# A column sum by eight router matmuls, placed after the second output projection, and 30 small matmuls in place of 5

## The edit

`sw` moves from behind `wo` 4 to behind `wo` 1 and from bank 3 to bank 5. The reduction over the channel tiles is no longer done by VectorE: TensorE adds the eight tiles of `swk` up in PSUM, with eight matmuls in place of one. `rtk` 0 then waits until `sw` has been read, since bank 5 is one of those that it writes. `swr` is gone, and what lies behind it in memory moves by 128 bytes. In `dec`, the five matmuls with a 3-D operand become five for each of the six chunks, of 8 columns each (16 for the last of five), into the same places.

```diff
     for d in range(8):
-        t += [("wo", d)] + ([("sw",)] if d == 4 else []) + ([("rtk", d - 2)] if d > 1 else [])
+        t += [("wo", d)] + ([("sw",)] if d == 1 else []) + ([("rtk", d - 2)] if d > 1 else [])
...
         elif k == "sw":
-            b = 3
+            b = 5
...
-    swr = at("swr", m0, [P, NE]); m0 += 128
...
             elif k0 == "dec":
                 b = claim(pe, s)
                 pe.wait_ge(dta_ready, 1)
-                sums = bk(b)[:, 0:288].rearrange("p (c n) -> p c n", n=48)
-                for col, (m, r0, r1) in zip((0, 8, 16, 24, 32), ((C_LE, 0, 8), (C_GE, 8, 16), (C_GT, 0, 8),
-                                                                 (C_LT, 8, 16), (C_ONE, 0, 16))):
-                    ins = mm(sums[:, :, col:col + r1 - r0], CT[:, m:m + P], dta[:, :, r0:r1], True, True)
+                for c in range(6):
+                    o = c * 48
+                    for col, (m, r0, r1) in zip((0, 8, 16, 24, 32), ((C_LE, 0, 8), (C_GE, 8, 16), (C_GT, 0, 8),
+                                                                     (C_LT, 8, 16), (C_ONE, 0, 16))):
+                        ins = mm(bk(b)[:, o + col:o + col + r1 - r0], CT[:, m:m + P], dta[:, c, r0:r1], True, True)
                 ins.then_inc(full[b], 1)
...
                 pe.wait_ge(swk_ready, 1)
-                mm(bk(b)[:, 0:NE], CT[:, C_ONE:C_ONE + P], swr[:, :], True, True).then_inc(full[b], 1)
+                for k in range(KD):
+                    ins = mm(bk(b)[:, 0:NE], CT[:, C_ONE:C_ONE + P], swk[:, k, :], k == 0, k == KD - 1)
+                ins.then_inc(full[b], 1)
             elif k0 == "rtk":
                 k = s[1]
                 b = claim(pe, ("rt",)) if k == 0 else plan[("rt",)][0]
                 if k == 0:
                     pe.wait_ge(wr_in, 16)
+                    job_read(pe, ("sw",))
...
-                    link(TT(swk[:, :, :], WR[:, :, :], hb(mods[:, 24:32, 0], NE), ALU.mult))
-                    V_.tensor_reduce(swr[:, :], swk[:, :, :].rearrange("p k n -> p n k"), AX.X, ALU.add).then_inc(*t(swk_ready))
+                    TT(swk[:, :, :], WR[:, :, :], hb(mods[:, 24:32, 0], NE), ALU.mult).then_inc(*t(swk_ready))
                     t.settle()
```

## What the kernel has to compute

```python
# state-space branch: decays from cumulative sums of dt * a within chunks of 128 positions
a_cs = jnp.cumsum((dt * a).reshape(b, nc, SSM_CHUNK, h), axis=2)
decay_to_end = jnp.exp(a_cs[:, :, -1:] - a_cs)
...
x = x + mod[2][:, None] * y                       # y holds the output projection w_o
h2 = _modulate(_rmsnorm(x, norm2_w[layer]), mod[3][:, None], mod[4][:, None])
...
scores = jax.nn.sigmoid((t @ w_router).astype(jnp.float32))     # t is h2
```

## Where the time went without the edit

| | us |
|---|---|
| median of 3 runs | 1238.36 (1235.49 to 1241.09) |
| the profiled execution | 1238.36 |
| its span | 1236.5 |
| TensorE busy in it | 1120.7 (91%) |
| VectorE busy in it | 562.1 (45%) |
| ScalarE busy in it | 312.0 (25%) |

### One profiled run, no edit

The page is one execution under the profiler, slowest core; times in us unless marked ns, Lnnn a source line. Parts: engine busy times, 40 slices in busy tenths (PEclk is TensorE's granted clock), DMA queues, the critical chain, the costliest instruction groups (busy, mean ns, idle before and its releaser), DMA issues.

```text
span 1236.5 us, 15883 instructions
## 1 busy us (share of the span) xinstructions
PE 1120.7 (91%) x5636; PEld 706.2 (57%) x5636; DVE 562.1 (45%) x986; ACT 312.0 (25%) x518; POOL 125.7 (10%) x178
## 2 busy tenths in 40 slices
PE   3699999988999999999999998999999999977782
PEld 0598878876666677777778787533333333322221
DVE  2768567643676677765554445512111111211115
ACT  2643222232433443332253333100000000000003
POOL 0000000000112001012000100022222211211110
PEclk8699999989999999999999998899999999999996
DMA  9223635440021111121222375899999999999965
GB/s 389 115 103 136 238 136 197 177 153 1 27 77 52 48 55 52 52 68 52 81 74 102 111 324 203 342 406 390 420 428 422 419 425 405 426 427 426 424 264 210
DMA packets 39572, 273.85 MB, mean 221 GB/s; under 512 B 7274, under 2 KB 7786, under 8 KB 27616
## 3 DMA queue, kind: packets, MB, share of 16 engines
q1 hardware_dynamic: 33920, 264.89, 53.4%
q0 software_dynamic: 5600, 8.26, 1.8%
HBM read 269.86 MB, written 13.37 MB: 229 GB/s over the span
## 4 chain that ended last, share of the span: by engine, by line
PE 73%; DMA 11%; DVE 9%; ACT 3%; issue 2%; SPq 1%; DVEq 0%; ACTq 0%; POOL 0%; POOLq 0%
PE psum L671 69%; DMA ering<-in_wb 8%; DMA hcx<-in_ctxT 2%; DVE amx L1632 2%; DVE sc L1621 1%; PE psum L687 1%; PE psum L937 1%; DVE ring_lo L1386 1%; DMA xr<-token_rows,idx 1%; PE psum L709 1%; DVE ytmp L1386 1%; ACT ring_hi L1107 1%; DVE amx L1633 0%; ACT E L1107 0%; ACT Hx L1107 0%
## 5 line engine op out<-in xcount | busy, mean ns | idle before, releaser
L671 PE MATMUL psum<-ering,xs 128*64 128x512 f32 x1056 | 237.3, 600 | 27.9 <-DMA ering<-in_wb 14.8
L671 PE MATMUL psum<-Hhi,ring_hi 128*128 128x512 f32 x472 | 191.5, 406 | 2.0 <-DVE ring_lo L1386 2.0
L671 PE MATMUL psum<-Hlo,ring_hi 128*128 128x512 f32 x472 | 185.2, 392 | 0.0
L671 PE MATMUL psum<-Hhi,ring_lo 128*128 128x512 f32 x472 | 183.9, 390 | 0.0
L671 PEld LDWEIGHTS psum<-ering,xs 128*64 128x64 f32 x1056 | 72.7, 137 | 169.6 <-issue 132.4
L1386 DVE TENSOR_TENSOR ring_lo<-ring,ring_hi 128x1024 fp32r<-128x1024 f32 x83 | 102.8, 1239 | 107.5 <-ACT ring_hi L1107 106.1
L1386 DVE TENSOR_TENSOR sg<-sg,psum 128x256 f32<-128x256 f32 x66 | 27.8, 421 | 260.6 <-ACT sg L1107 259.4
L671 PE MATMUL psum<-ering,at 128*64 128x512 f32 x528 | 119.4, 597 | 0.7 <-DVE ysb L1386 0.7
L1107 ACT ACTIVATE ring_hi<-ring 128x1024 fp32r<-128x1024 f32 x83 | 88.0, 1060 | 63.3 <-PE psum L671 52.4
L671 PEld LDWEIGHTS psum<-Hhi,ring_hi 128*128 128x128 f32 x472 | 88.7, 188 | 26.4 <-issue 8.0
L671 PEld LDWEIGHTS psum<-Hlo,ring_hi 128*128 128x128 f32 x472 | 88.7, 188 | 20.1 <-issue 2.6
(11 more groups left out here) (325 smaller groups left out, 1507.9 us busy)
## 6 DMA issues: line engine op xcount, KB each, us to landing
ering<-in_w SPq DMA_DIRECT2D x28, 2048.0 KB, 16.3
ering<-in_wb SPq DMA_DIRECT2D x28, 2048.0 KB, 19.8
ering<-in_wa SPq DMA_DIRECT2D x28, 2048.0 KB, 15.6
ring<-in_stream SPq DMA_DIRECT2D x87, 512.0 KB, 4.1
ada_ring<-in_stream SPq DMA_DIRECT2D x32, 512.0 KB, 3.3
ada<-in_adaw SPq DMA_DIRECT2D x4, 2048.0 KB, 17.6
gat<-expert_rows SPq DMA_DIRECT2D x4, 1024.0 KB, 8.1
Hx<-in_xT SPq DMA_DIRECT2D x1, 2048.0 KB, 16.7
```

The source lines that it names most:

```text
L671: return nc.tensor.matmul(out, lhsT, rhs, start=start, stop=stop)
```

## Measured

New time over old: 1.0154, so slower.

| | before | after |
|---|---|---|
| median, us | 1239.72 (4 runs, 1235.49 to 1242.61) | 1258.29 (4 runs, 1254.75 to 1260.20) |
| profiled execution, us | 1238.36 | 1261.96 |
| its span, us | 1236.5 | 1260.1 |

Ratio 1.0154, 95% interval 1.0133 to 1.0176: the change makes the kernel 18.6 us slower; 1256 was predicted, +17.9. The profiled execution after lies above its median, so its difference (23.6 us) is larger than that of the medians; what lies outside the two changed places is told apart under "The rest".

The account below looks back on a forecast made before the run. TensorE was taken to bound the changed stages, its delay passing into the DMA-bound expert stage. `dec` +5.6, `sw` +6.3 and clock +6 us on 1238.4 gave 1256 us, range 1248 to 1261.

Parts of the forecast that it names:

- The price of a short pair: TensorE in `dec` and `sw`: each weight load and matmul of few columns costs 0.111 us, whatever its columns.
- The wait: TensorE at `sw`'s new place, ahead of `wo` 2, stalls for VectorE's `swk`: +4.7 us.
- One fall of the clock in each place: TensorE drops to 1.2 GHz once in `dec` and once at `sw`: 3 us each, +6 us.
- the upper bound that I gave: Most that one clock fall could cost, a stretch as long as 46.0 to 56.1 us full of work: 5.1 us.
- up to 9 us: Sign in the profile after: `dec` as x60 takes 6.7 us or, with a clock fall, up to 9 us.
- 3.9 us of sparse work: Time of short pairs on TensorE before the clock fell at 759.3 us; both new sparse stretches were to outlast it.
- Passing on: A delay of the chain through `wo` and the routing moves the whole expert stage later, one for one.
- Nothing new is late: Behind `dec`, its evacuation and a weight-tile split on ScalarE and VectorE have 5.5 us of slack.
- `rtk` 0's new wait is free: VectorE copies `sw` while `wo` 2 runs for 5.6 us, so waiting for that read costs nothing.
- the removed reduction is worth nothing: VectorE's dropped 0.62 us reduction for `sw` lay beside TensorE's work, so no gain.
- Sum: Whole kernel: 5.6 for `dec`, 6.3 for `sw` and 6 for the clock make +17.9 us.
- the likeliest case: Clock falls in both `dec` and `sw`, chance 0.52, 1253 to 1260 us.

Follow-up runs that it names:

- dec_spread: Kernel before with the 30 matmuls of `dec` in six blocks of five between the query tiles and the next tile; ratio 1.0058, +8.0 us.
- swk_early: As sw_only, but VectorE computes `swk` in the step `wo` 0 and not `wo` 1; ratio 1.0023, +2.7 us against the kernel before.
- sw_only: Kernel after with the old five-matmul `dec`, so only the edit of `sw`; ratio 1.0077, +11.1 us against the kernel before.
- place_only: Kernel before with `sw` behind `wo` 1 in bank 5, keeping VectorE's reduction and the single matmul; ratio 1.0063, +8.5 us.
- dec_only: Kernel before with only the new 30-matmul loop in `dec`; ratio 1.0093, +11.2 us.
- dec_half: Kernel before with `dec` as 15 matmuls (30 pairs) of two chunks each; ratio 1.0054, +5.4 us.
- eight_wo4: As sw_only, but the eight `sw` matmuls stand at the old place behind `wo` 4 in bank 3; ratio 1.0005, +1.7 us against the kernel before.
- gate_early: Kernel before with the first gate tile (24 matmuls) moved between the second and third transposes of the state-space inputs; ratio 0.9973, -2.0 us.
- swk_first: As sw_only, but in step `wo` 1 VectorE writes `swk` ahead of the memsets and `dg`; ratio 1.0052, +5.4 us against the kernel before.

## Afterwards

### Why the prediction was right, and where a step of it was off

- *The price of a short pair* (0.111 us by the pair, not by the columns): right. dec_spread shows 5.6 us for 50 pairs, swk_early 1.7 us for 16.
- *The wait* (+4.7 us): 4.4 us in the profile after (4.25 of it recorded as a wait, against 3.7 in sw_only). The tile was in at 730.10, as the chain shows, and ScalarE began at 730.96. swk_early and place_only show that the wait, and not the matmuls, makes most of the cost of the move.
- *One fall of the clock in each place* (3 us each): both came. That at `sw` cost 3.2 us; I had put a part of it into the stall, but it came as the stall ended (735.7), so nearly all of it lay under work. **That at `dec` was mis-sized: 4.8 us, where I had put 3.** It lasted 10.2 us with work in all of it, close to the upper bound that I gave (5.1 us), and 7.2 us of it were still short pairs. `dec` itself took 10.1 us (159.25 - 149.17), outside the "up to 9 us" that I had named as its sign. I had also taken 3.9 us of sparse work as what the fall needs: it came after 2.8 us (after), 3.2 (dec_only) and 3.3 (dec_half). The 3.9 us were one case and no threshold; and eight_wo4's 24 pairs in 2.6 us, and the router's blocks of 8 pairs between two projections, went without a fall.
- *Passing on*: right in the main. The routing gives 1.5 us back, which I had not counted, and the expert stage, which starts 22.1 and ends 23.1 us later in the profile, is 1.0 us longer.
- *Nothing new is late, `rtk` 0's new wait is free, the removed reduction is worth nothing*: right as far as the runs can tell; no such wait shows in the profile, and eight_wo4, which has no reduction, is not told from the kernel before.
- *Sum*: +17.9 predicted, +18.6 measured. In the profile the two places add up to 19.6 us; the surplus at `dec` (1.8 us) is larger than the gap between forecast and median, and the wait was 0.3 us shorter than forecast. That the two numbers lie within 0.7 us of each other is partly luck, since the medians are uncertain by 2 to 3 us. The span given for the likeliest case (1253 to 1260) is also narrower than its own bounds: 1238.4 + 11.9 - 1.5 + 2 x 1.7 = 1252.2, and 1238.4 + 11.9 + 1.5 + 2 x 5.1 = 1262.0.

### What to carry to other kernels

Before moving a small step ahead on the engine that bounds the stage, look up when its operand is ready there: the wait costs its length and, at TensorE, the clock behind it too, as here for waits of 2.8 to 4.5 us. Small matmuls (8 to 48 columns here) cost by number, not by columns, so a strided operand that does in 5 what 30 would do is worth keeping; if there must be many, put them in short blocks between dense ones. Dense work that is ready can fill a gap of a few microseconds; gate_early gained 2 to 3 us by it.

### What the runs showed of the hardware that was not expected

The same instructions met the clock in different ways. Up to `wo`, sw_only has the instructions of the kernel before. From 555 to 570 us both are at the same steps, sw_only 0.8 us later, and TensorE is busy for 13.33 us in both; but it gets 62 matmul instructions done in one and 53 in the other. The granted clock was 1.00 in the kernel before and 0.77 in sw_only (down from 559 to 566 us, behind 16 short pairs and a wait of 1.7 us that the kernel before has too). Busy time by stretch, the kernel before and sw_only:
```profile
555.00:570.00 15.00, 13.33 (x62) 10.17 (x62) 6.87 (x13) 2.70 (x4) 1.04 (x1) 1.00 0.03 4
```
```profile
555.00:570.00 15.00, 13.33 (x53) 10.47 (x52) 4.37 (x10) 1.13 (x2) 0.24 (x1) 0.77 0.00 1
```
This one cost sw_only 2.9 us, and the longer stretch between 285 and 299 us in the kernel after 3.3 us. That is as much as a single edit of this study, so one profile doesn't tell an edit of that size. The profiled executions of sw_only, place_only, swk_first and gate_early all have a fall at this place, and each is the slowest of its group. What decides whether such a fall comes is not shown.

The Trainium skill (TensorE: Matmul & The Clock Gate, HAM oscillation — how this bites in real kernels) names idle gaps as what takes TensorE back to half rate. The trace agrees for place_only, where the clock fell while TensorE only waited:
```profile
726.00:727.00 1.00, 0.00 (x0) 0.00 (x0) 0.93 (x3) 0.00 (x0) 0.00 (x0) 0.77 0.00 0
```
`dec` after shows a fall with TensorE issuing short pairs without a gap: it is busy for all of the 1.00 us ahead of the fall at 152.0 (12 matmul instructions), and for all of the 10 us behind it.
